# Two-layer hybrid decoder step: turned blocks on PE, FFN columns among the attention output, and a new order of loads and norms

### What does this kernel compute?

```python
def layer(x, mk, mv, buf_a, buf_b, h0, lw):
    xn = rms_norm(x, g[0])
    hb, hc, hh, u, gc, gr = jnp.split(xn @ w_in, cuts, axis=-1)
    ya, new_a = causal_dwconv(hc * hh, buf_a, conv_a_w)
    y_conv = (hb * ya) @ w_conv_out
    uc, new_b = causal_dwconv(u, buf_b, conv_b_w)
    uc = uc + conv_b_b
    hseq, h_last = rg_lru(uc, h0, w_gate_a, b_gate_a, w_gate_x, b_gate_x, lru_lambda)
    y_rnn = hseq @ w_rnn_out
    z = jax.nn.sigmoid(gc) * y_conv + jax.nn.sigmoid(gr) * y_rnn
    x = x + rms_norm(z @ w_mix_out, g[1])
    x = x + rms_norm(cross_attend(rms_norm(x, g[2]), mk, mv, w_q_x, w_o_x), g[3])
    xn = rms_norm(x, g[4])
    gate, up = jnp.split(xn @ w_ffn_in, 2, axis=-1)
    x = x + rms_norm((jax.nn.silu(gate) * up) @ w_ffn_out, g[5])
    return x, new_a, new_b, h_last

def reference(...):
    for l in range(DEPTH):                  # DEPTH = 2, D_MODEL = 1024, D_FF = 2816
        mk, mv = mem_kv(mem_prompt, norm_gains[l, 6], w_kv_x[l])   # 256 memory tokens, 4 heads
        xp, na, nb, nh = layer(xp, mk, mv, zero_a, zero_b, zero_h, lw)
        xs, ma, mb, mh = layer(xs, cache_mem_k[l], cache_mem_v[l], state_conv_a[l], ...)
```

### What was edited?

- PE turns the nine normed blocks of the first pass and the two memory blocks of the first layer, by matmuls against an identity loaded at the beginning; ScalarE and VectorE copy them out of PSUM in turns. All other normed blocks are still turned by DMA.
- PE turns the sample probabilities (`pe_tp`), and VectorE copies them to `pt_s`; the DMA transposes of these leave SyncE's queue. The steps of a sample sequence (`sa1`, `sv`, `tp`, `sa2`) have new places in the list.
- The FFN's column blocks in halves become five (`NHF`), and each half is an item of its own: the first halves (`fa`, tokens 0 to 511) stand among the last `ao` blocks and behind them, the second halves (`fb`) after. The queries of the samples (`sq`) and, in pass 1, the samples' attention output come ahead of the `ao` blocks. The last norms of `mo` come after the second `sc` block.
- The squares of the norms go to a part of `R` instead of the `xt` slot.
- In the `in` stage the first projection `u` becomes an item of its own, and ScalarE's and VectorE's work on gates, `X` and the scan is moved later within a step.
- At the beginning the loads of `x`, the gains, `vec`, the memory blocks and the weights are issued in another order. The second layer's memory norms move into the FFN of the pass before.

```diff
-NHF = 3
+NHF = 5
...
         add("pre_end", 0, 0)
-        add("vecs", 0, 0)
         for l in range(DEPTH):
             for p in range(2):
-                if p == 0:
-                    gain(7 * l + 6, "mem", l, 0)
+                if (l, p) == (0, 0):
+                    gain(6, "mem", 0, 0)
                     for i in range(2):
-                        norm("mem", l, 0, i)
-                    add("mem_end", l, 0)
+                        norm("mem", 0, 0, i)
+                    add("mem_end", 0, 0)
                 add("open", l, p)
                 for c in range(NCH):
-                    blocks = [(n, c) for n in ("u", "hc", "hh", "hb")]
-                    add("in", l, p, c, blocks)
+                    add("u", l, p, c, [("u", c)])
+                    if p == 1 and c % 2 == 1:
+                        add("sv", l, 1, 9 + c // 2)
+                    add("in", l, p, c, [(n, c) for n in ("hc", "hh", "hb")])
+                    if (l, p, c) == (0, 0, 0):
+                        add("vecs", 0, 0)
                     if p == 0:
                         h, w = c // 2, c % 2
                         if c > 0:
                             self.add_kv2(add, l, c - 1)
                         add("kv1", l, w, h, [(("kk", "kv")[w], 2 * h + i) for i in range(2)])
                     elif c % 2 == 1:
-                        add("sv", l, 1, 9 + c // 2)
+                        add("tp", l, 1, 9 + c // 2)
                     else:
-                        if c > 0:
-                            add("sa2", l, 1, 9 + c // 2 - 1)
+                        add("sa2", l, 1, 8 + c // 2)
                         add("sa1", l, 1, 9 + c // 2)
                     if c > 0:
                         add("scan", l, p, c - 1)
@@ -293,48 +299,70 @@
                         self.add_kv2(add, l, 7)
                     if p == 1 and c in (0, 2, 4, 6):
                         add("sa2", l, 1, 12 + c // 2)
-                    if p == 1 and c in (1, 3, 5):
+                    if p == 1 and c in (0, 2, 4):
                         add("sa1", l, 1, 13 + c // 2)
                         add("sv", l, 1, 13 + c // 2)
+                    if p == 1 and c in (1, 3, 5):
+                        add("tp", l, 1, 13 + c // 2)
                 gain(7 * l + 1, "mo1", l, p)
                 gain(7 * l + 2, "mo2", l, p)
                 for b in range(8 + (p == 0)):
                     norm("mo", l, p, b)
-                add("mo_end", l, p)
                 for b in range(8):
                     self.tuse.append(("sc", l, p, b))
                     add("sc", l, p, b)
+                    if b == 1:
+                        add("mo_end", l, p)
                 gain(7 * l + 3, "ao1", l, p)
                 gain(7 * l + 4, "ao2", l, p)
-                for b in ((0, 1, 2, 3, 4, 5, 6, 7) if p == 0 else (0, 1, 2, 3, SBLK, 4, 5, 6, 7)):
-                    norm("ao", l, p, b, [("oc", i) for i in range(8)] if b == SBLK else ())
-                add("ao_end", l, p)
                 if p == 0:
                     add("sq", l, 0, 0, [("q", i) for i in range(8)])
+                else:
+                    norm("ao", l, p, SBLK, [("oc", i) for i in range(8)])
+                self.fj[(l, p)] = len(self.wlist)
+                for b in range(8):
+                    norm("ao", l, p, b)
+                    if b == 7:
+                        add("ao_end", l, p)
+                    if b >= 5:
+                        add("fa", l, p, b - 5, [(n, b - 5) for n in ("fg", "fu")])
+                for j in range(3, NHF):
+                    add("fa", l, p, j, [(n, j) for n in ("fg", "fu")])
                 if l == 0 and p == 0:
                     gain(0, "pre", 0, 1)
-                add("ffh", l, p, 0, [(n, j) for j in range(NHF) for n in ("fg", "fu")])
+                if l == 0 and p == 1:
+                    gain(13, "mem", 1, 0)
+                for j in range(NHF):
+                    add("fb", l, p, j)
                 for j in range(NHF, NJ):
                     add("ff", l, p, j, [("fg", j), ("fu", j)])
-                    if l == 0 and p == 0 and 4 <= j < 20 and j % 2 == 0:
-                        norm("pre", 0, 1, (j - 4) // 2)
-                        if j == 18:
+                    if l == 0 and p == 0 and 5 <= j < 21 and j % 2 == 1:
+                        norm("pre", 0, 1, (j - 5) // 2)
+                        if j == 19:
                             add("pre_end", 0, 1)
-                    if p == 0 and j in (6, 10, 14, 18, 21):
-                        add("sa2", l, 1, (j - 5) // 4)
-                    if p == 0 and j in (3, 7, 11, 15, 19):
-                        add("sa1", l, 1, (j - 3) // 4)
-                        add("sv", l, 1, (j - 3) // 4)
+                    if p == 0 and j in (8, 11, 15, 18, 21):
+                        add("sa2", l, 1, (8, 11, 15, 18, 21).index(j))
+                    if p == 0 and j in (5, 9, 12, 16, 19):
+                        add("sa1", l, 1, (5, 9, 12, 16, 19).index(j))
+                        add("sv", l, 1, (5, 9, 12, 16, 19).index(j))
+                    if p == 0 and j in (6, 10, 13, 17, 20):
+                        add("tp", l, 1, (6, 10, 13, 17, 20).index(j))
+                    if l == 0 and p == 1 and j in (8, 11):
+                        norm("mem", 1, 0, (j - 8) // 3)
+                        if j == 11:
+                            add("mem_end", 1, 0)
                 gain(7 * l + 5, "fo1", l, p)
                 if l == 0:
                     gain(7 * l + 7, "fo2", l, p)
                 for b in (range(8) if p == 0 else (SBLK, 0, 1, 2, 3, 4, 5, 6, 7)):
                     norm("fo", l, p, b)
                     if p == 0 and b % 2 == 0:
+                        if b > 0:
+                            add("sa2", l, 1, 4 + b // 2)
                         add("sa1", l, 1, 5 + b // 2)
                         add("sv", l, 1, 5 + b // 2)
                     if p == 0 and b % 2 == 1:
-                        add("sa2", l, 1, 5 + b // 2)
+                        add("tp", l, 1, 5 + b // 2)
                 add("fo_end", l, p)
...
+    def by_pe(self, key):
+        return key[0] == "pre" and key[2] == 0 or key[0] == "mem" and key[1] == 0
+
+    def evicted(self, key):
+        return ("act_did" if self.ti[key] % 2 == 0 else "dve_did", "tpx") + key
+
...
+    def pe_turn(self, key):
+        pe = self.pe
+        pe.wait_ge("ident_in", 0)
+        pe.wait_ge("dve_did", "xn", *key)
+        b = self.banks.take(pe, "pair", ("tp",) + key, [self.evicted(key)])
+        for k in range(NCH):
+            ins = pe.eng.matmul(self.ps[:, b * 1024 + k * 128:b * 1024 + (k + 1) * 128],
+                                self.tslot(key)[:, k * 128:(k + 1) * 128], self.ident, start=True, stop=True)
+        self.pe_done(ins, "tp", *key)
...
+    def pe_ff_half(self, l, p, c, hf, j):
+        pe = self.pe
+        self.wait_xnT(pe, "ff", l, p, "ab"[hf])
+        src = lambda k: self.xnT[:, k, hf * 512:(hf + 1) * 512]
+        b = self.banks.take(pe, "pair", ("ffh", l, p, c, hf), [("dve_did", "hh", l, p, c, hf)])
+        for i, n in enumerate(("fg", "fu")):
+            dst = self.ps[:, b * 1024 + i * 512:b * 1024 + i * 512 + 512]
+            self.pe_done(self.pe_group(j + i, [(dst, src)])[0], n + "h", l, p, c, hf)
+            if hf == 1:
+                if p == 1:
+                    self.pe_ff_s(l, n, c, j + i)
+                self.weights_over(j + i)
...
+    def pe_tp(self, l, s):
+        pe = self.pe
+        pe.wait_ge("ident_in", 0)
+        pe.wait_ge("dve_did", "ps", l, s)
+        b = self.banks.take(pe, "one", ("tp", l, s), [("dve_did", "pc", l, s)])
+        for mc in range(2):
+            ins = pe.eng.matmul(self.ps[:, b * 512 + mc * 128:b * 512 + (mc + 1) * 128],
+                                self.ps_s[:, mc * 128:(mc + 1) * 128], self.ident, start=True, stop=True)
+        self.pe_done(ins, "tp", l, s)
...
     def pe_sa2(self, l, s):
         pe = self.pe
-        pe.wait_ge("pts_in", l, s)
+        pe.wait_ge("dve_did", "pc", l, s)
...
+    def act_turn(self, key):
+        old, self.turned = self.turned, key
+        if old is not None and self.by_pe(old) and self.evicted(old)[0] == "act_did":
+            self.act.wait_ge("pe_did", "tp", *old)
+            self.act_do(self.act.eng.copy(out=self.tp_out(old), in_=self.pair("tp", *old).rearrange("p (k t) -> p k t", k=NCH)),
+                        "tpx", *old)
...
-        self.wait_tslot(act, key)
-        self.act_do(a.activation(out=self.tslot(key), in_=self.pair(*key), func=AF.Square, accum_out=st[:, 0:1]),
+        self.wait_stat(act, key)
+        self.act_do(a.activation(out=self.R[:, 22, :], in_=self.pair(*key), func=AF.Square, accum_out=st[:, 0:1]),
                     "sq1", *key)
...
-            elif kind == "sv":
-                sp.wait_ge("dve_did", "ps", l, c)
-                if c > 0:
-                    sp.wait_ge("pe_did", "sa2", l, c - 1)
```

(104 more changed lines are left out.)

275 lines of the change are left out of this document (133 added, 142 removed).

### Where does the old version spend its time?

The page is one execution under the profiler, slowest core; times in us unless marked ns, Lnnn a source line. Parts: engine busy times, 40 slices in busy tenths (PEclk is TensorE's granted clock), DMA queues, the critical chain, the costliest instruction groups (busy, mean ns, idle before and its releaser), DMA issues.

```text
span 2798.5 us, 38020 instructions; the slowest of 8 cores (2773.3 to 2798.5 us)
## 1 busy us (share of the span) xinstructions
PE 2448.8 (88%) x13336; PEld 1170.6 (42%) x13336; DVE 1298.8 (46%) x1536; ACT 1132.9 (40%) x1830; POOL 535.5 (19%) x1040
## 2 busy tenths in 40 slices
PE   0899996897888998699989999869979889978998
PEld 0455542443333443355435554334434334434544
DVE  1786266231367527511348842752224863653122
ACT  1786145352367416311238831542224761442111
POOL 0443100221023310021014421002201332001200
PEclk9999998999899999899999999989989999989999
DMA  9778859999554796876646686688974559696612
GB/s 177 126 137 137 173 117 158 172 195 149 154 106 83 137 182 134 169 107 93 147 140 132 125 195 99 141 170 136 149 148 108 92 91 201 137 153 143 102 27 98
DMA packets 302267, 380.67 MB, mean 136 GB/s; under 512 B 170752, under 2 KB 179072, under 8 KB 301056
## 3 DMA queue, kind: packets, MB, share of 16 engines
q0 software_dynamic: 102816, 204.52, 47.4%
q1 hardware_dynamic: 199264, 173.72, 24.3%
HBM read 487.94 MB, written 56.41 MB: 195 GB/s over the span
## 4 chain that ended last, share of the span: by engine, by line
PE 63%; DMA 9%; DVE 9%; ACT 8%; issue 6%; SPq 3%; DVEq 0%; ACTq 0%
PE ps L451 49%; PE ps L574 13%; DMA sb_xnT<-sb_xt 7%; DVE ps L1149 2%; SPq L1736 2%; ACT sb_xt L802 1%; DVE sb_xt L1166 1%; DVE t_ya L1175 1%; DMA q_pt_s<-q_ps_s 1%; DVE t_G L1198 1%; SPq L1722 1%; ACT t_uc L858 1%; ACT t_ya L895 1%; DVE sb_R L1218 0%; PE ps L696 0%
## 5 line engine op out<-in xcount | busy, mean ns | idle before, releaser
L451 PE MATMUL ps<-sb_xnT,sb_wring 128*128 128x512 bf16 (+1 forms) x7488 | 1409.7, 350 | 206.0 <-DMA sb_xnT<-sb_xt 79.1
L451 PEld LDWEIGHTS ps<-sb_xnT,sb_wring 128*128 128x128 bf16 x7488 | 671.2, 99 | 929.5 <-issue 265.2
L1462 POOL DMA_DIRECT2D sb_wring<-wb x528 | 280.2, 535 | 1075.4 <-PE ps L451 898.4
L574 PE MATMUL ps<-t_wfo,sb_R 128*128 128x512 bf16 x1408 | 314.9, 386 | 0.0
L1347 DVE TENSOR_TENSOR sb_R<-ps,t_sg 128x1024 bf16<-128x1024 f32 x76 | 93.1, 1225 | 422.5 <-PE ps L451 422.5
L802 ACT ACTIVATE sb_xt<-ps 128x1024 bf16<-128x1024 f32 x102 | 104.2, 1022 | 428.4 <-PE ps L574 280.0
L451 PE MATMUL ps<-sb_R,sb_wring 128*128 128x512 bf16 x1024 | 229.0, 379 | 0.9 <-ACT t_tc L968 0.9
L1027 ACT ACTIVATE t_sg<-ps 128x1024 f32<-128x1024 f32 x76 | 77.8, 1024 | 349.6 <-PE ps L451 349.4
L574 PEld LDWEIGHTS ps<-t_wfo,sb_R 128*128 128x128 bf16 x1408 | 138.5, 99 | 170.1 <-issue 12.4
L1145 DVE RECIPROCAL sb_stat<-sb_stat 128x1 f32<-128x1 f32 x102 | 16.5, 162 | 324.3 <-ACT sb_stat L806 324.2
L1149 DVE SCALAR_TENSOR_TENSOR ps<-ps,sb_stat,sb_gain 128x1024 f32<-128x1024 f32 x102 | 131.8, 1292 | 53.8 <-DMA sb_x<-xd 43.5
(11 more groups left out here) (140 smaller groups left out, 2385.0 us busy)
## 6 DMA issues: line engine op xcount, KB each, us to landing
sb_wring<-wb POOLq DMA_DIRECT2D x528, 256.0 KB, 6.9
t_wfo<-wb POOLq DMA_DIRECT2D x88, 256.0 KB, 6.4
sb_x<-xd SPq DMA_DIRECT2D x42, 512.0 KB, 5.8
xd<-sb_x SPq DMA_DIRECT2D x33, 512.0 KB, 2.9
q_ckT<-ck POOLq DMA_DIRECT2D x32, 512.0 KB, 9.0
q_cvs<-cv POOLq DMA_DIRECT2D x32, 512.0 KB, 9.1
sb_gain<-gains SPq DMA_DIRECT2D x26, 512.0 KB, 5.5
sb_x<-xp SPq DMA_DIRECT2D x20, 512.0 KB, 10.5
```

The source lines that it names most:

```text
L451: last.append(pe.eng.matmul(dst, w[:, k, :], src(k), start=(k == 0), stop=(k == NCH - 1)))
L574: ins = pe.eng.matmul(self.ps[:, b * 1024 + hf * 512:b * 1024 + hf * 512 + 512], lhs(k), rhs(k)[:, hf * 512:(hf + 1) * 512], start=(k == 0 ...
L1462: pool.eng.dma_start(out=self.wblk(j), in_=self.d["wb"][l, WB_OF[name] + i]).then_inc(*self.C.up("w_in%d" % (j % NW), j, by=16))
```

### How fast was the old version?

| | |
|---|---|
| time, median of 3 runs | 2790.28 us (2787.88 to 2890.36) |
| time of the profiled execution | 2800.03 us |
| its span, slowest core | 2798.5 us (cores 2773.3 to 2798.5) |
| PE busy | 2448.8 us, 88% of the span |
| DVE, ACT, POOL busy | 1298.8, 1132.9, 535.5 us |
| DMA | 380.67 MB, mean 136 GB/s |
| granted TensorE clock, mean of the cores | 0.958 to 0.962 |

### Faster or slower?

New time over old: 0.9626, so faster.

The changed kernel takes 2692.44 us (median of 5 runs, lowest 2684.01) against 2790.28 us. The ratio to the kernel before is 0.9626, 95% interval [0.9604, 0.9649]: faster by 3.7%. By the ratio that is 104 us of 2790, which the text uses throughout; the two medians are 98 us apart. Ratios are of executions in which both dies ran at the same clock; the others are left out.

The account below looks back on a forecast made before the run. PE sets the time, so only its waits can be gained: 32 + 42 + 60 + 25 + 8 = 167 us, less than 10 for new matmuls and 25 taken back, so 135 in all: 2655 us, range 2605 to 2712.

Parts of the forecast that it names:

- First halves among the last attention blocks fill the wait at the FFN's door: 60 us.: Mixer output to FFN: PE idle about 150 us in four passes; first halves recover 40%, 60 us, not waits inside norms' chains.
- Two small matmuls and a copy replace the waits for the samples' probabilities; of the longest, 10 us stay: 42 us.: PE waits 54.5 us for turned probabilities, longest 25.2 at first FFN output; some 10 us stay for late x, gain 42.
- The cost of the new matmuls: On PE, small matmuls that turn blocks: an estimated 5 to 10 us, mostly inside waits; less than 10 in the sum.
- At the beginning 32 us.: Start: PE waits 63 us for DMA-turned blocks; with PE turning them, first projection at about 30 us, gain 32.
- The input stage 25 us: Input stage: waits such as the 31.4 us for the first tap fall to about half; with smaller ones, 25 us.
- the second layer's memory norms 8: The second layer's memory norms give a gain of 8 us.
- Moved waits and fuller queues take 25 back.: Whole kernel: moved waits and fuller DMA queues take some gains back; 25 us taken off the sum.
- The rival: Ring of ten weight blocks runs dry behind five split blocks, turned-block waits move to VectorE's norms: gain some 50, 2740 us.

### Why was the prediction wrong in its terms?

The forecast was faster, 2655 us within 2605 to 2712, a gain of 135 us. Measured were 2692 us and, by the ratio of 0.9626, a gain of 104 us. The direction held and the time lies in the range, but by luck: the largest gain came from a part of the change that had no term in the sum, and the two largest terms of the sum, 60 and 42 us, failed in their mechanism.

**The main cause of the measured gain was not in the sum.** It is one small part of the change: the squares of the norms, whose values nobody reads, went to a free block of `R` instead of a slot of `xt`. Before, ScalarE waited 145.6 us in 37 waits for DMA transposes that were still reading the slot it wanted to overwrite, all of them between the mixer's output and the FFN's output, and the square stands at the head of the chain square, root, reciprocal, norm, transpose on which PE hangs there. The changed kernel has no such wait on ScalarE, and PE's waits for the norms' statistics at the blocks of rows fell from 50.7 to 5.2 us. The kernel before with this part alone took 2740.47 us, 55 us faster (ratio 0.9804 [0.9761, 0.9847]); the changed kernel with this part taken out took 2748.08 us, 56 us slower than with it. The prediction had looked at PE's waits, which name VectorE's statistics as the releaser, and did not follow them one engine further to what ScalarE waited for. The Trainium skill ("Perfetto Trace Analysis", section "Optimization Strategy") says that a gap that repeats along a stretch can mean too few buffers for the next tile. The trace fits that: `xt` has three slots, and the wait came back 37 times. The runs took a use away from the slots; none added a slot.

**"First halves among the last attention blocks fill the wait at the FFN's door: 60 us."** This step failed, and the runs show the opposite of it. The door is the first FFN projection, which needs the turned blocks. The prediction said that the wait there would be filled and the waits inside the norms' chains would stay. From the mixer's output to the FFN's output PE's waits for statistics or turned blocks at the projections were 70 us in all before (26.1, 6.7, 24.6 and 12.9 us by passes) and 72 us in the changed kernel (16.9, 19.4, 15.9 and 19.9 us), while the waits at the blocks of rows, which hang on the norms' chains, fell from 50.7 to 5.1 us, and did so too when only the squares were moved (to 1.2 us). The stretches did get 56 us shorter, near the 60 of the term, but not by this step: with all halves behind the attention blocks the kernel took 2675.78 us (ratio 0.9576 [0.9539, 0.9614]), no slower than the changed kernel, and PE's waits at the door were 44 us instead of 72.

**"Two small matmuls and a copy replace the waits for the samples' probabilities; of the longest, 10 us stay: 42 us."** This step failed. On the slowest core the wait of 25.2 us at the first FFN output became one of 25.6 us, and the one in the second layer grew from 15.8 to 28.8 us (on the other seven cores of the changed kernel it was 10.2 to 17.5 us). What is late is not the turning of the block but the data for it: VectorE's first norm there stood 26.5 us for x, whose load SyncE had issued behind 34 us of transposes for the next pass. With the three loads ahead of the transposes the time fell by another 36 us, to 2656.44 us (ratio 0.9496 [0.9478, 0.9515]). With the samples turned by DMA at the new places it fell by 16 us (2673.9 us, ratio 0.957 [0.9531, 0.9608]), since PE then meets the late data one block later. The prediction had seen the late loads of x and let only 10 us of them stay; PE would have had to go on with a third block for that, and its own turning stops it one block earlier. The short waits did go: by the median over the cores this chain's waits fell from 46.9 to 21.1 us with the new places alone, and to 36.8 with PE's turning. The two runs' intervals overlap a little, so that the 16 us of time are likely rather than shown. The cost of the new matmuls was put at less than 10 us; they were busy for 11.1 us at the beginning, inside PE's wait, and for 9.0 us with the samples.

**"At the beginning 32 us."** 21 us in the profile: the first projection starts at 42 us, not 30. It waits for all eleven turned blocks, the memory blocks at 39.9 and 41.3 us included, while the prediction counted loads, norms and copies, but not that blocks which the projection doesn't read stand ahead of it. That is about half of the 12 us missed: the ninth and last block of x was turned at 35.5 us, so the pace of these nine made the other half. With these blocks turned by DMA it starts at 56.5 us and the kernel takes 2704.09 us (ratio 0.9667 [0.9618, 0.9717]), an interval that overlaps that of the changed kernel.

**"The input stage 25 us, the second layer's memory norms 8."** The input and z stretches got 37.6 us shorter, 11.7 of them in the second layer's pass 0, where the memory norms had stood. But with the old order inside the steps the kernel took 2689.09 us (ratio 0.9615 [0.9598, 0.9631]), the same as with the new: the 11 us more that the input stage of the first layer's pass 1 took in that trace did not reach the time. So the order inside the steps, on which the 25 us rested, is worth less than 8 us. In the same trace these stretches stay 23.7 us shorter than before, 13.6 of them where the memory norms had stood; no run takes the memory norms back alone, so their 8 us are neither shown nor refuted.

**"Moved waits and fuller queues take 25 back."** The rival, that the weight ring would run dry behind the five split blocks, did not come: no wait for `sb_wring` stands in PE's list of waits. What seems to have been given back is PE's turning of the samples, 16 us, and perhaps the interleaving, 14 us; both come from intervals that overlap that of the changed kernel. The turned blocks' waits did not grow into more than they were (70 and 72 us).

What stays open: the parts do not add up to 104 us by single runs. Squares 55 and first blocks 11, less 16 for PE's turning of the samples, leave some 54 us (68 if the interleaving costs 14) for the samples' places, the memory norms, the loads' order and what was not taken apart (where the samples' queries and the last mixer norms stand).

### What carries over to other kernels?

Follow a wait of the critical engine through every engine to its end: here PE waited for VectorE, that for ScalarE, and that for a slot which it needed only as a dump for values that nobody reads. Give such a dump a place of its own before reordering anything. When a wait keeps its length and changes its name, its cause is further up: look into the issue order of the queue behind it, and put loads needed now ahead of transposes needed later. And each step moved onto an in-order engine is a new place where that engine can be stopped.

### What did the runs show of the hardware?

Issuing eight DMA transposes from DRAM, of 128 rows of x each, kept SyncE's queue for 34.07 us in the kernel before and 33.94 us in the changed kernel, about 4 us each, while a load of x behind them landed in some 5 us. It isn't a constant: with the loads ahead of them the same eight took 52.30 us.

Turning a 128x1024 block on PE took 1.01 us for eight matmuls, at a time when VectorE's norm of it took 1.28 us. At the beginning not PE but what it waited for, VectorE's normed blocks, set the pace: the turned blocks started 1.4 to 5.5 us apart, three of them at 2.6 to 2.7 us.

With the squares moved alone, PE's busy time between the mixer's and the FFN's output fell by 12 us for the same matmuls (1046.3 to 1034.1 us) while PE's idle time there fell by 54 us. So fewer gaps in PE's work came with a second gain, a fifth of the 66 us that the stretches lost. How much of it is the clock's is not shown: it rose from 0.95 to 0.97 and from 0.94 to 0.96 in the two stretches whose busy time fell by 5.5 and 7.7 us, but also from 0.94 to 0.96 in the first, where the busy time fell by 0.2 us.
